# The step from attention to the experts, rebuilt: router on column groups, choice by match_replace, norm factor in the one-hot

## The edit

The router's products swap sides: the weights (32 columns) are the stationary operand in four column groups, so that the logits come out transposed, as four partial sums; a product with a stacked identity ("fold") adds and turns them back. The four chosen experts are found by match_replace in place of comparisons and a scan. The rows kept for the gather are plain x: the norm factor goes into the one-hot matrix and the gain into the copy of the gathered, transposed rows, which moves from ScalarE to VectorE in every expert. GpSimd's two multiplications and the broadcast load of the gain fall away. The biases of the first expert are multiplied before the choice is known. `keep_busy` puts products that nobody reads into TensorE's queue.

```diff
@@ TensorE
-            def router(t):
+            def router(t, half):
                 pe.wait_ge(sem("rw_ready"), 1)
-                copied(pe, ("x2T", t, 0)), copied(pe, ("x2T", t, 1))
-                o = take(("lg", t))
-                for c in range(KC):
-                    m = pe.matmul(o[:, 0:NE], x2T[:, c, t * P:(t + 1) * P], rw[:, c * NE:(c + 1) * NE],
-                                  start=(c == 0), stop=(c == KC - 1))
-                done(m, ("lg", t))
+                copied(pe, ("x2T", t, half))
+                o = ps[bank["lgT", t][0]] if half else take(("lgT", t))
+                for g in range(4):
+                    c = 4 * half + g
+                    m = pe.matmul(o[32 * g:32 * g + 32, 0:P], rw[:, c * NE:(c + 1) * NE], x2T[:, c, t * P:(t + 1) * P],
+                                  start=(half == 0), stop=(half == 1), skip_group_check=True)
+                if half:
+                    done(m, ("lgT", t))
+
+            def choice(t):
+                pe.wait_ge(sem("fold_ready"), 1)
+                copied(pe, ("lgT", t))
+                o = take(("lg", t))
+                done(pe.matmul(o[:, 0:NE], lgT[:, t, :], fold, start=True, stop=True), ("lg", t))
+
+            def keep_busy(n):
+                for _ in range(n):
+                    pe.matmul(bS1[:, 0:256], ident, xt[:, 0, 0:256], start=True, stop=True, skip_group_check=True)
...
             project("yg", 1, 0)
             turn_x2(0, 0)
             turn_x2(0, 1)
+            turn_x2(1, 0)
+            router(0, 0)
+            router(0, 1)
             project("yg", 1, 1)
-            router(0)
-            turn_x2(1, 0)
+            banks_out(7)
+            choice(0)
+            keep_busy(2)
             turn_x2(1, 1)
-            router(1)
+            router(1, 0)
+            keep_busy(1)
+            router(1, 1)
+            keep_busy(1)
+            choice(1)
+            banks_out(0, 1)
+            pe.wait_ge(sem("btab_landed"), 48)
+            pe.wait_ge(sem("eb_ready"), 1)
+            biases(0)
...
             done(m, ("pos",))
+            keep_busy(2)
             banks_out(2, 3)
-            pe.wait_ge(sem("h2_ready"), T2)
-            pe.wait_ge(sem("btab_landed"), 48)
+            pe.wait_ge(sem("h2_ready"), 3)
...
             gather(0, 0, first=True)
+            keep_busy(2)
             turn_rows(0, first=True)
-            banks_out(0, 1, 4, 5, 6, 7)
-            pair(0, 0, 0)
+            keep_busy(2)
+            banks_out(4, 5, 6)
+            pair(0, 0, 0, head=True)
@@ ScalarE
-            for t in range(T2):
-                copied(act, ("yg", t, 1))
-                act_(h2[:, t, :], xt[:, t, :], ACT.Square, accum_out=ssx2[:, t:t + 1]).then_inc(sem("ssx2_ready"), 1)
-                for i in range(2):
-                    evac4(("x2T", t, i), x2T[:, 4 * i:4 * i + 4, t * P:(t + 1) * P])
-                root(ssx2[:, t:t + 1], "msx2_ready", "rms2_ready", t + 1)
-                act.wait_ge(sem("rstd2_ready"), t + 1)
-                nc.scalar.mul(place_of_runs(h2[:, t, :]), rows_of_runs(xt[:, t, :]), ssx2[:, t:t + 1])\
-                    .then_inc(sem("h2_scaled"), 1)
+            copied(act, ("yg", 0, 1))
+            act_(nsa[:, 0:1024], xt[:, 0, :], ACT.Square, accum_out=ssx2[:, 0:1]).then_inc(sem("ssx2_ready"), 1)
+            x2_out(0, 0)
+            x2_out(0, 1)
+            root(ssx2[:, 0:1], "msx2_ready", "rms2_ready", 1)
+            act_(nsa[:, 1024:1536], xt[:, 1, 0:512], ACT.Square, accum_out=ssx2h).then_inc(sem("ssx2_ready"), 1)
+            x2_out(1, 0)
+            read(copy(lgT[:, 0, :], full(act, ("lgT", 0))[:, 0:P]), ("lgT", 0))
+            copy(place_of_runs(h2[:, 0, :]), rows_of_runs(xt[:, 0, :])).then_inc(sem("h2_ready"), 1)
+            kept(1, 0)
+            copied(act, ("yg", 1, 1))
+            act_(nsa[:, 1536:2048], xt[:, 1, 512:1024], ACT.Square, accum_out=ssx2[:, 1:2]).then_inc(sem("ssx2_ready"), 1)
+            x2_out(1, 1)
+            root(ssx2[:, 1:2], "msx2_ready", "rms2_ready", 2)
+            kept(1, 1)
@@ GpSimd
-            pool.wait_ge(sem("gain2_landed"), 16)
-            for t in range(T2):
-                pool.wait_ge(sem("h2_scaled"), t + 1)
-                link_as(G.tensor_tensor(place_of_runs(h2[:, t, :]), place_of_runs(h2[:, t, :]), rows_of_runs(gain2),
-                                        ALU.mult), "h2_ready")
@@ VectorE
                 link(V.max(m8[:, t, :], lg[:, t, :]))
-                thr = bcast(m8[:, t, 3:4], [P, NE])
-                V.tensor_tensor(eq_[:, t, :], lg[:, t, :], thr, ALU.is_equal)
-                link(V.tensor_tensor(gt_[:, t, :], lg[:, t, :], thr, ALU.is_gt))
-                link(V.tensor_reduce(need[:, t:t + 1], gt_[:, t, :], AX.X, ALU.add))
-                link(V.tensor_tensor_scan(cum[:, t, :], ones[:, 0:NE], eq_[:, t, :], need[:, t:t + 1], ALU.mult, ALU.add))
-                link(V.scalar_tensor_tensor(out=eq_[:, t, :], in0=cum[:, t, :], scalar=4.0, in1=eq_[:, t, :],
-                                            op0=ALU.is_le, op1=ALU.mult))
-                link_as(V.tensor_tensor(chosen[:, t, :], gt_[:, t, :], eq_[:, t, :], ALU.add), "mask_ready")
+                link(V.memset(m8[:, t, 4:8], -PAD))
+                link(V.match_replace(rest[:, t, :], m8[:, t, :], lgp[:, t, :], PAD))
+                link_as(V.tensor_tensor(chosen[:, t, :], rest[:, t, 0:NE], lg[:, t, :], ALU.not_equal), "mask_ready")
...
             second_rstd(1)
+            link_read(V.tensor_copy(lgT[:, 1, :], full(dve, ("lgT", 1))[:, 0:P]), ("lgT", 1))
             logits(1)
             choose(1)
...
-                    ins = V.tensor_scalar(m_sel[buf][:, t, :], iota, posm[:, t, bass.ds(e, 1)], None, ALU.is_equal)
+                    ins = V.tensor_scalar(m_sel[buf][:, t, :], iota, posm[:, t, bass.ds(e, 1)], ssx2[:, t:t + 1],
+                                          ALU.is_equal, ALU.mult)
...
+            def turned_out(buf, m):
+                dve.wait_ge(sem("rows_turned"), m + 1)
+                V.tensor_tensor(m_hT[buf].rearrange("p (c h n) -> p c h n", c=4, h=2),
+                                bT1[:, :].rearrange("p (c h n) -> p c h n", c=4, h=2),
+                                bcast(g2.rearrange("p h c -> p c h").unsqueeze(3), [P, 4, 2, CAP]), ALU.mult)\
+                    .then_inc(sem("eT_read"), 1)
@@ VectorE, each expert
                         .then_inc(sem("act_ready"), 1)
+                    turned_out(1 - par, it * 2 + par + (r + 1))
                     used(dve, r, turn, CHUNKS * i + 6 * par + 5)
```

More of the change, by code:

```diff
@@ L34 @@
 BIG = 1e30
+PAD = 3e38
 DH = 64
@@ L92 @@
              ("s1",): "qk_turned", ("ss", 1): "attention", ("o", 1): "scan", ("oT", 1): "inverse",
-             ("lg", 1): "turned_input", ("pos",): "tables"}
+             ("lgT", 1): "turned_input", ("pos",): "tables"}
+BANKS = {("lg", 1): 4, ("pos",): 5}
 REGIONS = {"qk_turned": 4, "attention": 5, "inverse": 6, "scan": 7, "turned_input": 8, "tables": 9}
@@ L158, in pe_front_order @@
           ("o", 1), ("yn", 1, 0), ("yn", 1, 1), ("yg", 0, 0), ("oT", 1), ("yg", 0, 1),
-          ("yg", 1, 0), ("x2T", 0, 0), ("x2T", 0, 1), ("yg", 1, 1), ("lg", 0), ("x2T", 1, 0), ("x2T", 1, 1), ("lg", 1), ("pos",)]
+          ("yg", 1, 0), ("x2T", 0, 0), ("x2T", 0, 1), ("x2T", 1, 0), ("lgT", 0), ("yg", 1, 1), ("lg", 0), ("x2T", 1, 1), ("lgT", 1), ("lg", 1), ("pos",)]
     return j
@@ L168, in bank_plan @@
             b = 6 + job[1]
+        elif job in BANKS:
+            b = BANKS[job]
         else:
@@ L232, in hybrid_block @@
         gain = nsa[:, 3904:4928]
-        gain2 = nsa[:, 0:1024]
         ident = cst[:, C_ID:C_ID + P]
@@ L318, in hybrid_block @@
         mc, dc = stat(8), stat(8)
-        lg = stat(64).rearrange("p (t n) -> p t n", t=T2)
+        lgp = stat(2 * (NE + 4)).rearrange("p (t n) -> p t n", t=T2)
+        lg = lgp[:, :, 0:NE]
+        rest = stat(2 * (NE + 4)).rearrange("p (t n) -> p t n", t=T2)
         m8 = stat(16).rearrange("p (t n) -> p t n", t=T2)
-        gt_ = stat(64).rearrange("p (t n) -> p t n", t=T2)
-        eq_ = stat(64).rearrange("p (t n) -> p t n", t=T2)
         chosen = stat(64).rearrange("p (t n) -> p t n", t=T2)
-        cum = stat(64).rearrange("p (t n) -> p t n", t=T2)
-        need = stat(2)
+        ssx2h = stat(1)
+        fold = stat(NE)
+        g2 = stat(8).rearrange("p (h c) -> p h c", h=2)
         posm = stat(2 * (NE + 1)).rearrange("p (t n) -> p t n", t=T2)
@@ L332, in hybrid_block @@
         x2T = hT
+        lgT = nsa[:, 2048:2304].rearrange("p (t n) -> p t n", t=T2)
         m_hg = nsa[:, 0:512]
@@ L490, in _ @@
                          a["router_w"][0].rearrange("(c p) n -> p c n", p=P)).then_inc(sem("rw_landed"), 16)
+            sp.dma_start(g2, a["ffn_norm_g"][0].rearrange("(h p c) -> p h c", h=2, c=4)).then_inc(sem("gain2_landed"), 16)
             for i, nm in enumerate(("exp_b_down", "exp_b_gate", "exp_b_up")):
@@ L494, in _ @@
                 load(name)
-            full(sp, ("hidT",))
```

(102 more changed lines are left out.)

## What the kernel has to compute

```python
x = x + concat([o_nsa, o_gdn]) @ w_out
h = rms_norm(x, ffn_norm_g)             # x * rsqrt(mean(x^2) + eps) * g
logits = h @ w_router + b_router        # 256 x 32
top_val, top_idx = top_k(logits, 4)     # ties: the lower index
gates = softmax(top_val)
# each expert e, on the rows that chose it:
gate = minimum(h @ wg[e] + bg[e], 7)
up = clip(h @ wu[e] + bu[e], -7, 7)
y = ((up + 1) * gate * sigmoid(1.702 * gate)) @ wd[e] + bd[e]
x = x + sum over chosen experts of gates * y
```

## The kernel as it stood

| | before |
|---|---|
| median of 3 runs | 1160.23 us (1159.47 to 1162.91) |
| profiled execution, own time | 1164.89 us |
| profiled execution, span | 1163.1 us |
| TensorE busy | 1089.6 us (94%) |
| VectorE / ScalarE / GpSimd busy | 321.6 / 213.2 / 38.9 us |
| DMA, slices 5 to 12 of 40 (29 us each) | 91, 163, 191, 298, 288, 428, 428, 426 GB/s |
| DMA, whole span | 430.93 MB, mean 371 GB/s |
| TensorE's idle time ended by a weight chunk's landing | 9.9 + 2.5 + 2.5 us |

### Profiler output for the unedited kernel

How to read it: one execution, slowest core, us unless ns; L and a number is a source line. 1 busy time by engine, 2 the same in 40 slices (tenths; PEclk the granted TensorE clock), 3 DMA queues, 4 the chain that set the end, 5 groups by cost and what they waited for, 6 DMA issues and landing times.

```text
span 1163.1 us, 12735 instructions
## 1 busy us (share of the span) xinstructions
PE 1089.6 (94%) x5122; PEld 447.1 (38%) x5122; DVE 321.6 (28%) x660; ACT 213.2 (18%) x410; POOL 38.9 (3%) x43
## 2 busy tenths in 40 slices
PE   6999999899999999999899999989898999999986
PEld 4577587533333333333233333323232333333332
DVE  2377745321212222121212221212121212121221
ACT  3246753311111110101011101110101010101010
POOL 0001240100000000000000000000000000000000
PEclk9999999879999999999999999999999999999999
DMA  9724245779999999999999999999999999999994
GB/s 330 254 89 128 91 163 191 298 288 428 428 426 429 426 429 428 428 426 429 425 428 428 427 427 428 427 428 428 427 429 428 428 427 429 428 427 428 428 426 162
DMA packets 46585, 430.93 MB, mean 371 GB/s; under 512 B 7556, under 2 KB 13148, under 8 KB 22076
## 3 DMA queue, kind: packets, MB, share of 16 engines
q1 hardware_dynamic: 46524, 430.06, 89.2%
HBM read 429.00 MB, written 1.05 MB: 370 GB/s over the span
## 4 chain that ended last, share of the span: by engine, by line
PE 65%; DMA 24%; DVE 4%; ACT 3%; issue 2%; SPq 1%; DVEq 0%; ACTq 0%
PE bank L964 42%; DMA ring<-in_exp_w_up_dram 15%; DMA tables<-in_exp_w_up_dram 8%; PE bank L1004 3%; PE bank L584 3%; PE bank L571 3%; PE bank L601 3%; ACT nsa L1046 3%; PE bank L841 2%; PE bank L945 2%; PE bank L928 2%; DVE nsa L1774 1%; PE bank L592 1%; DVE nsa L1770 1%; PE bank L992 1%
## 5 line engine op out<-in xcount | busy, mean ns | idle before, releaser
L964 PE MATMUL bank<-ring,nsa 128*64 128x512 f32 x2464 | 547.7, 598 | 19.7 <-DMA ring<-in_exp_w_up_dram 9.9
L964 PEld LDWEIGHTS bank<-ring,nsa 128*64 128x64 f32 x2464 | 172.5, 138 | 376.5 <-issue 339.0
L1046 ACT ACTIVATE nsa<-bank 128x512 f32<-128x512 f32 (+6 forms) x187 | 95.2, 543 | 506.3 <-PE bank L928 254.0
L1779 DVE COPY nsa<-bank 64x512 f32<-64x512 f32 x32 | 22.2, 694 | 273.9 <-PE bank L964 273.9
L1765 DVE TENSOR_SCALAR nsa<-bank 128x512 f32<-128x512 f32 x32 | 22.1, 692 | 239.3 <-PE bank L964 239.3
L1043 ACT ACTIVATE nsa<-nsa 128x512 f32<-128x512 f32 (+2 forms) x35 | 21.1, 607 | 345.5 <-DVE nsa L1765 345.5
L964 PE MATMUL bank<-nsa 128*64 128x512 f32 x304 | 69.2, 597 | 3.9 <-DMA nsa<-in_exp_w_up_dram 2.5
L964 PE MATMUL bank<-tables,nsa 128*64 128x512 f32 x304 | 68.6, 593 | 3.6 <-DMA tables<-in_exp_w_up_dram 2.5
L1004 PE MATMUL bank<-nsa 128*128 128x512 f32 x128 | 59.5, 604 | 12.5 <-ACT nsa L1046 12.5
L1770 DVE TENSOR_SCALAR nsa<-bank 128x512 f32<-128x512 f32 x32 | 22.1, 692 | 170.7 <-PE bank L964 170.7
L928 PE MATMUL bank<-rA,nsa 128*64 128x512 f32 x264 | 64.0, 607 | 0.9 <-DVE nsa L1745 0.9
(11 more groups left out here) (196 smaller groups left out, 650.6 us busy)
## 6 DMA issues: line engine op xcount, KB each, us to landing
ring<-in_exp_w_gate_dram SPq DMA_DIRECT2D x52, 2048.0 KB, 36.2
ring<-in_exp_w_down_dram SPq DMA_DIRECT2D x51, 2048.0 KB, 34.7
ring<-in_exp_w_up_dram SPq DMA_DIRECT2D x50, 2048.0 KB, 36.9
nsa<-in_exp_w_up_dram SPq DMA_DIRECT2D x7, 2048.0 KB, 35.5
tables<-in_exp_w_up_dram SPq DMA_DIRECT2D x7, 2048.0 KB, 37.0
ring<-in_w_in_dram SPq DMA_DIRECT2D x6, 2048.0 KB, 11.6
nsa<-in_exp_w_gate_dram SPq DMA_DIRECT2D x6, 2048.0 KB, 37.8
tables<-in_exp_w_gate_dram SPq DMA_DIRECT2D x6, 2048.0 KB, 39.3
```

Source lines behind the costliest of these rows:

```text
L964: i = pe.matmul(o[64 * fh:64 * fh + 64, :], lt, w[:, c, 512 * fh:512 * fh + 512], start=(opens and cc == 0), stop=(cc == 7), skip_group_ch ...
L1046: return nc.scalar.activation(o, i, ACT.Copy)
```

## Measured

Faster: a run takes 0.53% less time than it did.

| | before | after |
|---|---|---|
| median, same comparison, 7 runs each | 1162.5 us | 1156.46 us |
| ratio, 95% interval | | 0.9947 [0.9933, 0.9961] |
| profiled execution, own time | 1164.89 us | 1156.46 us |
| profiled execution, span | 1163.1 us | 1154.3 us |
| first ring slot comes free (its reload is issued) | 246.72 us | 237.06 us |

The change is faster by 0.53%, some 6 us. Six of the seven runs after lie between 1155.65 and 1157.51 us; one took 2358.22 us, about the length of two passes over the experts (both kernels have a second pass for lists of more than 64 rows), is left out of the ratio and stays unexplained.

The account below looks back on a forecast made before the run. Weight transfers pace the expert loop, so the end follows the first ring slot's release. Savings of 2.3, 0.4, 1.5, 1.9, 0.8, 1.2 and 2.2 us sum to 10.3 us: 1150 us, range 1146.5 to 1155.5 us.

Parts of the forecast that it names:

- The release of the first ring slot sets the end: Weight transfers pace the expert loop, so an earlier first free ring slot was expected to reach the end in full.
- The sum of 10.3 us: Total of the savings counted on the chain through handover and first streams; about half of it needs the full clock.
- The second router and the order around it: Only its second half stays behind the last transposes: 2.0 us less 0.5 us for fold and copy, 1.5 us gained.
- The choice of experts: Second block: dropping VectorE's scan and GpSimd's multiply saves about 2.3 us, two fewer links 0.4 us.
- The gather: Takes 3.69 us, the same one later 1.75 us: 1.9 us saved if the unread products hold the clock.
- The first streams: First 64 stream products of the expert loop take 16.14 us, later ones 13.91 us: 2.2 us saved.
- positions and transposes: Shorter position products and transposes in the handover were to bring 0.8 us.
- biases: The biases, 1.91 us, move ahead in the handover; the rows' copy on VectorE is then exposed: 1.2 us.
- The multiply that holds up VectorE: VectorE's second-block scan takes 2.55 us against 0.2 us, ending with GpSimd's gain multiply; dropping both saves about 2.3 us.
- The time of 1150 us: Forecast time of the whole kernel, range 1146.5 to 1155.5 us; chance 0.91 for faster by over 0.3%.
- Half of it needs the full clock, some 5 us stay without it: If TensorE's clock falls all the same, some 5 us of the 10.3 us stay, near 1155 us.
- The copy on VectorE in every expert: Rows' copy on TensorE's path, 0.7 us for each of 32 experts: 22 us, mostly hidden; 1167 us; chance of slower 0.03.

## Afterwards

### Why the prediction was near in its sum and wrong in its time

The prediction was 1150 us; the change took 1156.46 us. The main cause of the measured gain is TensorE's clock. The kernel before with twelve unread products alone took 1158.02 us against 1162.77 us; the change without its unread products took 1160.83 us; the whole change took 1156.46 us. So holding the clock brings 4.4 to 4.75 us of the 6 us (the whole change stood in a comparison of its own, with before at 1162.5 us), and the rebuilt handover 1.6 us on top of a held clock (1158.02 less 1156.46); without the held clock its 1.9 us cannot be told from nothing (ratio 0.9990 [0.9978, 1.0003]).

- **The release of the first ring slot sets the end: borne out by all traces.** This is the moment at which one of the ten weight buffers comes free and its next load is issued. The prediction read its part from transfers at 428 GB/s in the expert loop and near rest at 240 to 245 us. In eight traces of five kernels the first release came between 237.06 and 247.39 us, and the span ended 916.4 to 917.7 us behind it. Behind the first stream product that stretch varies twice as much, from 920.5 to 923.1 us, so the end goes with the release. From the two traces of before and after, 9.66 us at the release became 8.8 us in the span: the last awaited weights landed 892.06 instead of 891.12 us behind the release, and the transfers ran at 351 and 383 GB/s in the two windows of 5 us around it. Why they fell short of 428 GB/s there was not tried.
- **The sum of 10.3 us: near, 9.66 us in the traces.** The prediction added up what the chain up to the first release would lose. The second router and the order around it were put at 1.5 us; the logits came 1.42 us earlier (227.33 to 225.91 us). The choice of experts was put at 2.7 us and measured 2.93 us. The gather was put at 1.9 us and measured 1.75 us. The first streams were put at 2.2 us, and measured 2.27 us up to the first release. What was over-counted lies between: from the mask to the gather 0.21 us and from the gather's end to the first stream 1.08 us, 1.3 us together where 2.0 us were counted (positions and transposes 0.8, biases 1.2). There the unread products stood in the way themselves: they held TensorE's queue in front of the transposes to 231.88 us, when the rows had been copied at 231.46 us.
- **The router's 1.5 us: the size by luck, the cause wrong.** The prediction put them down to the four column groups and to the shorter second half behind the last transposes. With unread products alone, the old second router took 1.96 instead of 3.01 us, so about 1 us of the 1.42 us came with the clock.
- **The multiply that holds up VectorE: shown.** With the old choice put back into the change, where GpSimd does not work at that time, the scan took 0.28 instead of 2.54 us.
- **The time of 1150 us: wrong, and here the step failed.** The sum was read from one traced execution of 1164.89 us and taken off the first median, 1160.23 us. Those are different runs of the handover. Over 37 later runs the kernel before scattered from 1159.16 to 1166.22 us, and the time went with the mean clock (correlation -0.75). A median run should therefore hold less to be won than the traced one, though none was traced. Taken off its own run, 10.3 us give 1154.6 us. The miss of 6.5 us is made up of 4.7 us for the base (1164.89 less 1160.23), 0.6 us of the sum, 0.9 us on the way from the release to the end of the span, and 0.4 us between span and run time (1.79 us before, 2.16 us after).
- **"Half of it needs the full clock, some 5 us stay without it": too much for the rebuild, too little for the clock.** Without the products the release came 5.35 us earlier than in the trace before, as forecast, but the median fell by only 1.9 us: four traced executions of before, 1164.89 to 1165.99 us, were all on its long side. The products alone brought the release 7.26 us forward, and the rebuild on top of them 2.40 us more (239.46 to 237.06 us). So of the 9.66 us, counted from that long trace, three quarters come without any rebuilding: several terms counted as the rebuild's are shorter at the full clock by themselves, like the router (1.96 instead of 3.01 us), the transposes of the gathered rows (0.44 instead of 1.11 us) and the biases (1.02 instead of 1.91 us).
- **The copy on VectorE in every expert, the rival that would have cost 22 us before what the waits hide: did not happen.** TensorE's waits for weights in front of the streams went from 9.9 to 11.4 us in the largest group, and the stretch behind the release kept its length within 1.3 us in all traces, with the copy on ScalarE or on VectorE.

That the clock accounts for all of the scatter of the kernel before is not shown: no short run of it was traced, and runs with the same mean clock of 0.989 differ by 5.6 us.

### What to carry to other kernels

Where a stage has gaps and low clock ahead of a transfer-bound loop, try first to fill TensorE's gaps with products that nobody reads: here twelve of them gave about three quarters of what the whole change gave (4.75 of some 6 us), and the runs scattered over 1.6 instead of 6 us. Place them with care, since they also take their turn in the queue: 0.4 us of the path in the change was theirs. A sum read from one trace belongs to that execution: take it off that execution's own time, compare that time with the median, and expect less where the traced run is a long one. Before a term is booked to a rebuilt step, ask what the old step would take at the full clock. Work that GpSimd does beside a chain of small VectorE steps can cost its whole length there, whichever step it meets.

### What the runs showed of the hardware

- TensorE's granted clock fell from 1.00 to 0.50 in the kernel before at 224.9 us, while the engine was busy without a gap from 224.2 us on, after a gap of 0.94 us; it was back only at 245.4 us, when the engine had worked without a gap since 237.8 us. In the other three traces of this kernel it fell at 224.2, 225.6 and 225.9 us and was back 20.5 us later each time, as in the first. Without the unread products the change's clock rose at 233.2 us, shortly before the gather's end, stayed up in the gaps behind it, and fell again at 236.7 us, 0.7 us after the dense streams had begun. A low clock can thus hit work that is dense itself. The Trainium skill, "TensorE: Matmul & The Clock Gate", Part 1, says that the point at which the clock rises varies from run to run; the traces of the kernel before agree: it rose 3.9 to 5.3 us behind the first stream product. That this makes the scatter of 7 us before, against under 2 us with the clock held, is not shown.
- A VectorE operation with two inputs in SBUF, 0.2 to 0.3 us long, was held to the end of GpSimd's multiply in five of five traces that have both: 2.54, 2.69, 2.72, 2.84 and 2.86 us. One with a single input passed beside it in 0.19 us. The Trainium skill, "GPSIMD Engine Reference", section 1, says that the two engines share their SBUF interfaces, with contention for VectorE instructions with two SBUF inputs; the traces agree, and show that the wait lasts until the multiply ends.
- Four router products of 128 columns in four column groups took 0.43 us for half of the sum, at the full clock; the eight old ones of 32 columns took 1.96 us at the full clock for the whole, 3.01 us where the clock fell.
